# Redrawn instruction order, and one product of layer 1 cut from 128 to 16 columns

**Trace summary.** How to read it: one execution, slowest core, us unless ns; L and a number is a source line. 1 busy time by engine, 2 the same in 40 slices (tenths; PEclk the granted TensorE clock), 3 DMA queues, 4 the chain that set the end, 5 groups by cost and what they waited for, 6 DMA issues and landing times.

```text
span 784.8 us, 24088 instructions; the slowest of 8 cores (769.5 to 784.8 us)
## 1 busy us (share of the span) xinstructions
PE 683.8 (87%) x8527; PEld 491.9 (63%) x8611; DVE 557.7 (71%) x1282; ACT 476.8 (61%) x929; POOL 229.4 (29%) x290
## 2 busy tenths in 40 slices
...
GB/s 183 189 172 122 28 26 146 29 155 52 116 180 3 176 56 56 49 110 82 169 151 154 192 191 125 56 129 151 127 127 137 75 116 97 129 76 175 42 43 81
...
## 3 DMA queue, kind: packets, MB, share of 16 engines
...
...
## 4 chain that ended last, share of the span: by engine, by line
PE 47%; DMA 22%; issue 10%; DVE 10%; ACT 7%; SPq 1%; POOL 1%; DVEq 0%; ACTq 0%; POOLq 0%
PE psb L633 13%; PE psb L628 9%; DMA hd<-t_hx 8%; PE psb L658 7%; DMA yp<-t_EA 4%; PE psb L981 3%; DMA rd<-t_EA 3%; DMA t_EA<-hd 3%; DMA t_Wab<-wab 2%; DVE t_EA L1367 2%; PE psb L845 2%; PE psb L830 1%; PE psb L1046 1%; DMA t_hx<-xp 1%; PE psb L716 1%
## 5 line engine op out<-in xcount | busy, mean ns | idle before, releaser
L1367 DVE SCALAR_TENSOR_TENSOR t_EA<-psb,t_par,t_EA 128x256 f32<-128x256 f32 x288 | 119.7, 474 | 3.3 <-ACT t_EA L1117 3.1
L658 PE MATMUL psb<-t_EA,t_Wab 128*128 128x259 bf16 x768 | 101.7, 281 | 4.9 <-DVE t_R L1530 0.7
L658 PEld LDWEIGHTS psb<-t_EA,t_Wab 128*128 128x128 bf16 x768 | 73.2, 100 | 23.5 <-issue 10.0
L633 PE MATMUL psb<-t_Wab,t_EA 128*128 128x512 bf16 (+3 forms) x392 | 81.8, 353 | 4.5 <-DMA t_Wab<-wab 2.0
L628 PE MATMUL psb<-t_EA,t_Wab 128*128 128x128 bf16 (+1 forms) x1088 | 66.4, 219 | 1.5 <-ACT t_EA L1165 0.6
L628 PE MATMUL psb<-t_xb,t_Wab 128*128 128x128 bf16 (+1 forms) x1088 | 65.8, 220 | 0.0
L628 PEld LDWEIGHTS psb<-t_EA,t_Wab 128*128 128x128 bf16 x1088 | 62.2, 98 | 4.4 <-issue 3.0
L628 PEld LDWEIGHTS psb<-t_xb,t_Wab 128*128 128x128 bf16 x1088 | 62.0, 99 | 1.9
L633 PE MATMUL psb<-t_Wab,t_xb 128*128 128x512 bf16 (+1 forms) x255 | 61.2, 383 | 1.8 <-issue 1.1
L633 PEld LDWEIGHTS psb<-t_Wab,t_EA 128*128 128x128 bf16 (+1 forms) x408 | 39.1, 101 | 36.0 <-issue 7.9
L1165 ACT ACTIVATE t_EA<-psb,t_negM 128x512 bf16<-128x512 f32 (+2 forms) x72 | 45.5, 659 | 18.5 <-PE psb L716 16.1
...
## 6 DMA issues: line engine op xcount, KB each, us to landing
...
```

What stands on the lines that cost most here:

```text
L633: i = e.matmul(bank[b][0:NT, 0:n], lhsT=xT[:, k, 0:NT], rhs=W[:, k, 0:n], start=(k == 0), stop=(k == 7))
L658: i = e.matmul(bank[b][:, 0:259], lhsT=WC(c)[:, j, k, :], rhs=XT[u % 2][:, k, :], start=(k == 0), stop=(k == 7))
L1367: e.scalar_tensor_tensor(out=yv[k % 4], in0=bank[bk][:, r:r + 256], scalar=w, in1=yv[k % 4], op0=ALU.mult, op1=ALU.add).then_inc(dve_tap)
```

**Old kernel.**

| what | value |
|---|---|
| time, median of 3 | 786.86 us (784.66 to 787.73) |
| profiled execution | 786.43 us, span 784.8 us on the slowest core |
| spans of the eight cores | 769.5 to 784.8 us |
| TensorE matmul busy | 683.8 us (87%) |
| VectorE busy | 557.7 us (71%) |
| ScalarE busy | 476.8 us (61%) |
| GpSimd busy | 229.4 us (29%) |
| granted TensorE clock, mean of the slowest core | 0.973 of full speed |
| chain that ended last | PE 47%, DMA 22%, issue 10%, DVE 10%, ACT 7% |

**Task.**

```python
# layer 0, per 64-token block
sol = lax.linalg.triangular_solve(a_mat, rhs, left_side=True, lower=True, unit_diagonal=True)
...
# layer 1
POOL_SIZES = (2, 4, 8, 16)
for gi, w in enumerate(POOL_SIZES):
    cols = slice(gi * C_GROUP, (gi + 1) * C_GROUP)
    lo = cs[:, POOL_HIST + 1 - w:POOL_HIST + 1 - w + T, cols]
    cnt = jnp.minimum(pos[POOL_HIST:] + 1, w).astype(f32)
    means.append((hi[..., cols] - lo) / cnt[None, :, None])
pooled = jnp.concatenate(means, axis=-1) - u.astype(f32)
```

**Change tried.** The tables of all five engines (ORDER_PE, and those of ScalarE, VectorE, GpSimd and SyncE) are replaced by newly drawn ones. They hold the same steps in another order, and TensorE's steps write other PSUM banks. They were drawn with a count of each change between matmuls on 128x128 tiles and on 64x64 tiles. Apart from that, EP's product with the rows of the tile before covers the first 16 of 128 output positions.

```diff
 ORDER_PE = """
...
-AS.3.0.1:7 NB.5:3 SK.1:2 DG.1.1:4 NB.6:2 PC.2.2.3:6 DK.1.0:37 DK.1.1:42 SO:3 AC.1:7 PQ.5:4 PK.5:2 AV.2.1:0 L1.1:6 AS.3.1.0:3
-AS.3.1.1:0 LR.1.2:6 SK.2:3 LX.1.2:07 AV.3.0:6 AT.4:0 LR.1.4:3 PQ.6:7 LX.1.4:63 PC.3.0.0:4 LR.1.8:2 SK.3:1 PC.3.0.1:6 PC.3.0.2:3
-LX.1.8:12 LR.1.16:0 PC.3.0.3:1 AS.4.0.0:2 AS.4.0.1:5 PK.6:0 PC.3.1.0:4 LX.1.16:62 LR.1.32:6 AV.3.1:3 PC.3.1.1:2 PC.3.1.2:1
-LX.1.32:56 G.3.0:5 LC1.1:6 PC.3.1.3:4 AC.2:2 PC.3.2.0:3 LC2.1:7 DT.2.0:6 G.4.0:0 DW.1.0:2 DW.1.1:7 PC.3.2.1:1 AV.4.0:4 DT.2.1:6
...
+AS.3.0.0:0 AS.3.0.1:6 DG.1.1:7 AS.3.1.0:4 PC.2.2.3:0 DK.1.0:65 SK.1:7 DK.1.1:26 DV.1:5 AS.3.1.1:4 AV.2.1:2 L1.1:6 PQ.5:4 AT.4:5
+PQ.6:6 AS.4.0.0:3 LR.1.2:0 AC.2:5 SK.2:7 PK.5:2 AV.3.0:7 LX.1.2:03 LR.1.4:0 LX.1.4:73 SK.3:0 PC.3.0.0:5 SO:7 LR.1.8:3 AS.4.0.1:0
+PC.3.0.1:4 LX.1.8:23 PC.3.0.2:7 PC.3.0.3:2 LR.1.16:3 PC.3.1.0:5 LX.1.16:04 LR.1.32:3 PK.6:0 AV.3.1:4 LX.1.32:72 PC.3.1.1:3 G.3.0:1
+LC1.1:7 PC.3.1.2:2 AV.4.0:4 LC2.1:7 PC.3.1.3:5 PC.3.2.0:3 PC.3.2.1:4 G.4.0:7 DT.2.0:2 DT.2.1:5 DW.1.0:6 DW.1.1:0 G.3.1:2
...
@@ -1022,7 +1023,7 @@
                         i = e.matmul(out, lhsT=cu[:, cc], rhs=blo[:, ch // 2, :], start=False, stop=True)
                     else:
                         e.matmul(out, lhsT=cu[:, cc], rhs=bcur[:, ch // 2, :], start=True, stop=False)
-                        i = e.matmul(out, lhsT=pr[:, cc], rhs=bprev[:, ch // 2, :], start=False, stop=True)
+                        i = e.matmul(bank[b][:, c * NT:c * NT + 16], lhsT=pr[:, cc], rhs=bprev[:, ch // 2, 0:16], start=False, stop=True)
                 i.then_inc(pe_p1)
                 free[b] = (act_p1, 2 * q + n + 1)
```

More of the change, by code:

```diff
@@ L62 @@
[L62 to L65, removed]
@@ L106 @@
[L106 to L108 removed]
+NB.0:0 PC.0.0.0:1 PQ.0:2 NB.1:3 NB.2:4 PK.0:5 MX:6 PC.1.0.0:7 PC.1.0.1:0 PC.1.0.2:1 PQ.1:3 PC.1.0.3:4 PK.1:6 PQ.2:7 MY:0
@@ new lines @@
+PC.0.1.0:2 PC.1.1.0:5 PC.1.1.1:3 PC.1.1.2:2 PK.2:6 PC.1.1.3:0 AT.0:1 DT.0.0:4 PC.0.2.0:4 PC.1.2.0:1 AS.0.0.0:5 DY2.0:3 AS.0.0.1:7
+AS.0.0.2:5 AS.0.0.3:6 AS.0.0.4:7 G.0.0:5 AV.0.0:2 NB.3:6 AS.0.1.0:0 AS.0.1.1:7 AS.0.1.2:3 AS.0.1.3:0 AS.0.1.4:4 PC.1.2.1:7 G.0.1:3
+DG.0.0:2 PC.1.2.2:0 AT.1:4 AV.0.1:2 AT.2:6 PC.1.2.3:5 G.1.0:4 AS.1.0.0:2 AS.1.1.0:1 PQ.3:7 NB.4:0 DK.0.0:25 PK.3:1 DV.0:0 L1.0:2
+PC.2.0.0:6 AV.1.0:5 LR.0.2:3 PC.2.0.1:0 PC.2.0.2:2 PC.2.0.3:4 LX.0.2:35 LR.0.4:6 PC.2.1.0:3 AV.1.1:5 PQ.4:0 PK.4:2 LX.0.4:46
@@ new lines @@
+AC.0:7 PC.2.1.1:1 LR.0.8:4 AS.2.0.0:6 DT.1.0:5 LX.0.8:34 DW.0.0:7 G.2.0:4 PC.2.1.2:6 PC.2.1.3:3 DT.1.1:1 AS.2.0.1:5 AV.2.0:0
+PC.2.2.0:2 AS.2.1.0:1 AT.3:5 PC.2.2.1:0 DY2.1:6 PC.2.2.2:3 AS.2.1.1:6 G.1.1:4 SW:16 DG.1.0:7 G.2.1:1 SK.0:6 NB.5:7 AC.1:2 NB.6:5
+AS.3.0.0:0 AS.3.0.1:6 DG.1.1:7 AS.3.1.0:4 PC.2.2.3:0 DK.1.0:65 SK.1:7 DK.1.1:26 DV.1:5 AS.3.1.1:4 AV.2.1:2 L1.1:6 PQ.5:4 AT.4:5
+PQ.6:6 AS.4.0.0:3 LR.1.2:0 AC.2:5 SK.2:7 PK.5:2 AV.3.0:7 LX.1.2:03 LR.1.4:0 LX.1.4:73 SK.3:0 PC.3.0.0:5 SO:7 LR.1.8:3 AS.4.0.1:0
@@ new lines @@
+PC.3.0.1:4 LX.1.8:23 PC.3.0.2:7 PC.3.0.3:2 LR.1.16:3 PC.3.1.0:5 LX.1.16:04 LR.1.32:3 PK.6:0 AV.3.1:4 LX.1.32:72 PC.3.1.1:3 G.3.0:1
+LC1.1:7 PC.3.1.2:2 AV.4.0:4 LC2.1:7 PC.3.1.3:5 PC.3.2.0:3 PC.3.2.1:4 G.4.0:7 DT.2.0:2 DT.2.1:5 DW.1.0:6 DW.1.1:0 G.3.1:2
+AS.4.1.0:1 AS.4.1.1:6 SA.1.0:03 AC.3:5 G.4.1:4 SB.1.0:16 AT.5:5 NB.7:0 PC.3.2.2:3 NB.8:7 PC.3.2.3:1 AS.5.0.0:6 SA.1.1:05 AV.4.1:7
+DG.2.0:5 AS.5.0.1:7 AS.5.1.0:6 DY2.2:0 AV.5.0:7 PQ.7:3 DG.2.1:6 SB.1.1:10 AS.5.1.1:7 PK.7:2 AT.6:5 DK.2.0:61 DK.2.1:06 PC.4.0.0:1
@@ new lines @@
+PC.4.0.1:5 L1.2:0 AS.6.0.0:7 DV.2:6 AS.6.0.1:4 AS.6.1.0:0 LR.2.2:7 OC.0.0:4 PC.4.0.2:1 LX.2.2:57 AV.5.1:0 LR.2.4:5 AS.6.1.1:7
+G.5.0:4 LX.2.4:67 PC.4.0.3:5 PC.4.1.0:3 AV.6.0:2 LR.2.8:6 PC.4.1.1:7 PC.4.1.2:0 AC.4:4 AT.7:6 LX.2.8:15 G.6.0:4 PC.4.1.3:2
+PC.4.2.0:6 PC.4.2.1:1 LR.2.16:5 AC.5:3 G.5.1:7 PC.4.2.2:3 PC.4.2.3:0 G.6.1:2 PQ.8:5 LX.2.16:46 LR.2.32:1 AS.7.0.0:4 NB.9:6 NB.10:3
+LX.2.32:01 PK.8:4 AS.7.0.1:6 AS.7.1.0:0 LC1.2:1 OC.1.0:3 PC.5.0.0:7 PC.5.0.1:6 DT.3.0:1 LC2.2:3 G.7.0:0 PC.5.0.2:2 DW.2.0:7
@@ new lines @@
+DW.2.1:6 PC.5.0.3:3 AV.6.1:5 PC.5.1.0:4 PC.5.1.1:1 DT.3.1:7 PQ.9:6 AS.7.1.1:5 SA.2.0:27 SB.2.0:32 PK.9:5 AC.6:7 G.8.0:3 AT.8:2
+O.0.0:7 DY2.3:2 PC.5.1.2:4 PC.5.1.3:1 AV.7.0:2 DG.3.0:0 G.7.1:6 DK.3.0:50 AS.8.0.0:7 AS.8.0.1:2 AS.8.1.0:3 DG.3.1:7 PQ.10:5
+DK.3.1:07 AS.8.1.1:2 AV.7.1:3 AT.9:4 SA.2.1:12 DV.3:3 L1.3:0 PC.5.2.0:7 LR.3.2:4 AS.9.0.0:1 AS.9.0.1:3 AS.9.1.0:0 AV.8.0:6
+PC.5.2.1:4 LX.3.2:21 SB.2.1:36 LR.3.4:0 G.8.1:2 LX.3.4:13 AV.8.1:6 NB.11:0 NB.12:1 LR.3.8:7 PC.5.2.2:3 PC.5.2.3:4 AS.9.1.1:0
@@ new lines @@
+G.9.0:7 LX.3.8:10 LR.3.16:3 AV.9.0:1 AC.7:4 PK.10:0 LX.3.16:63 PC.6.0.0:4 LR.3.32:6 PC.6.0.1:1 LX.3.32:32 LC1.3:6 PC.6.0.2:3
+AV.9.1:2 PC.6.0.3:6 LC2.3:7 AT.10:5 PC.6.1.0:0 DW.3.0:4 AC.8:1 DT.4.0:7 DT.4.1:2 DW.3.1:5 PC.6.1.1:1 AS.10.0.0:4 G.10.0:5 PQ.11:7
+PK.11:3 PC.6.1.2:6 PC.6.1.3:4 AS.10.0.1:2 G.9.1:0 G.10.1:1 NB.13:2 NB.14:5 AS.10.1.0:0 AS.10.1.1:7 AC.9:3 G.11.0:1 AV.10.0:2
+AT.11:6 DY2.4:4 PC.6.2.0:0 DG.4.0:2 PC.6.2.1:6 AS.11.0.0:4 AS.11.0.1:3 PQ.12:7 PK.12:5 PC.6.2.2:4 DK.4.0:30 PC.6.2.3:6 PQ.13:2
@@ new lines @@
+DG.4.1:1 AS.11.1.0:3 PC.7.0.0:0 AS.11.1.1:1 PC.7.0.1:4 DK.4.1:67 AV.10.1:5 PK.13:3 AT.12:6 L1.4:7 PC.7.0.2:1 PC.7.0.3:0
+AS.12.0.0:6 LR.4.2:4 AC.10:7 AS.12.0.1:5 AV.11.0:6 LX.4.2:47 PQ.14:5 AS.12.1.0:4 LR.4.4:7 PC.7.1.0:1 PC.7.1.1:0 AV.11.1:4
+PC.7.1.2:7 LX.4.4:62 PC.7.1.3:3 LR.4.8:6 AS.12.1.1:2 PC.7.2.0:4 PC.7.2.1:6 LX.4.8:21 PK.14:0 LR.4.16:2 G.12.0:1 LX.4.16:27
+PC.7.2.2:3 PC.7.2.3:2 DV.4:7 AT.13:4 G.11.1:6 G.12.1:1 NB.15:7 O.0.1:4 O.1.0:3 LR.4.32:2 NB.16:4 OC.1.1:7 PQ.15:6 AS.13.0.0:5
+AV.12.0:0 PK.15:4 AV.12.1:3 PC.8.0.0:5 PC.8.0.1:7 AC.11:0 PQ.16:2 O.1.1:3 PC.8.0.2:1 PC.8.0.3:0 SA.3.0:64 AS.13.0.1:5 AS.13.1.0:7
@@ new lines @@
+AS.13.1.1:6 G.13.0:3 SB.3.0:45 AV.13.0:7 OC.2.0:6 AT.14:1 PC.8.1.0:0 AC.12:4 PK.16:5 PC.8.1.1:6 AV.13.1:4 G.14.0:1 G.13.1:7
+O.2.0:3 AS.14.0.0:4 AS.14.0.1:0 SA.3.1:62 PC.8.1.2:4 AS.14.1.0:5 PC.8.1.3:6 PC.8.2.0:2 PC.8.2.1:0 AS.14.1.1:3 G.14.1:1 AT.15:4
+O.2.1:6 LX.4.32:52 OC.2.1:4 G.15.0:0 SB.3.1:75 AS.15.0.0:2 PC.8.2.2:6 AV.14.0:3 LC1.4:7 AV.14.1:5 PC.8.2.3:2 AS.15.0.1:4 AC.13:1
+AS.15.1.0:7 AS.15.1.1:3 G.16.0:1 AT.16:5 O.3.0:4 LC2.4:0 DT.5.0:7 AC.14:3 DT.5.1:6 DW.4.0:5 AV.15.0:2 DW.4.1:0 G.15.1:3
@@ new lines @@
+AS.16.0.0:7 SA.4.0:54 AS.16.0.1:2 AV.15.1:6 O.3.1:7 AV.16.0:4 AS.16.1.0:2 G.16.1:5 DY2.5:6 SB.4.0:14 OC.3.0:0 O.4.0:7 DG.5.0:2
+O.4.1:6 DG.5.1:1 DK.5.0:47 DK.5.1:02 O.5.0:3 SA.4.1:14 AS.16.1.1:7 L1.5:0 SB.4.1:21 E2.0:4 LR.5.2:7 O.5.1:0 LX.5.2:21 AV.16.1:7
+DV.5:4 EU.0.0:2 LR.5.4:1 EU.0.1:4 LX.5.4:57 EG.0.0:1 LR.5.8:6 E2.1:5 EG.0.1:7 LX.5.8:32 EP.0.0:6 OC.3.1:5 EU.1.0:3 LR.5.16:2
+EU.1.1:5 LX.5.16:61 EP.0.1:2 EP.1.0:4 EM.0.0:7 LR.5.32:3 EM.0.1:6 O.6.0:1 EO.0.0:2 LX.5.32:74 E2.2:6 EO.0.1:3 LC1.5:5 OC.4.0:7
@@ new lines @@
+DT.6.0:4 DT.6.1:6 LC2.5:2 EU.2.0:3 DW.5.0:5 DW.5.1:2 EU.2.1:0 EM.1.0:4 EG.1.0:1 O.6.1:7 O.7.0:6 DY2.6:3 EP.1.1:0 EG.1.1:5 EG.2.0:2
+SA.5.0:31 O.7.1:4 OC.4.1:7 EM.1.1:6 E2.3:3 DG.6.0:0 EG.2.1:7 DK.6.0:15 O.8.0:2 SB.5.0:60 EO.1.0:3 DG.6.1:1 EO.1.1:5 DK.6.1:60
+EU.3.0:1 EP.2.0:6 L1.6:0 O.8.1:4 EP.2.1:2 LR.6.2:6 EM.2.0:3 EG.3.0:5 EM.2.1:0 LX.6.2:21 EP.3.0:3 AC.15:6 SA.5.1:72 LR.6.4:0
+EO.2.0:1 LX.6.4:70 EO.2.1:2 SB.5.1:70 EG.3.1:3 OC.5.0:7 LR.6.8:0 EU.3.1:6 E2.4:0 LX.6.8:71 O.9.0:6 AC.16:2 EP.3.1:7 LR.6.16:0
@@ new lines @@
+EU.4.0:1 LX.6.16:04 EU.4.1:6 DV.6:0 LR.6.32:2 EG.4.0:4 LX.6.32:10 E2.5:2 EG.4.1:5 EM.3.0:1 EM.3.1:0 LC1.6:2 EU.5.0:6 LC2.6:7
+EO.3.0:3 EO.3.1:1 OC.5.1:2 DT.7.0:0 EP.4.0:7 DW.6.0:6 DW.6.1:4 EP.4.1:3 DT.7.1:1 O.9.1:2 O.10.0:5 EU.5.1:0 SA.6.0:64 EG.5.0:1
+DY2.7:6 O.10.1:4 SB.6.0:73 E2.6:6 EM.4.0:2 EM.4.1:5 EG.5.1:7 DK.7.0:03 DG.7.0:6 EU.6.0:2 DG.7.1:5 EP.5.0:6 EO.4.0:1 EG.6.0:5
+DK.7.1:62 EP.5.1:0 EO.4.1:3 SA.6.1:76 L1.7:0 DV.7:2 SB.6.1:14 LR.7.2:7 EG.6.1:3 OC.6.0:0 LX.7.2:27 EM.5.0:6 EM.5.1:1 LR.7.4:4
@@ new lines @@
+O.11.0:2 LX.7.4:07 EU.6.1:6 LR.7.8:4 O.11.1:1 E2.7:0 EO.5.0:7 EO.5.1:4 LX.7.8:20 EU.7.0:7 EP.6.0:4 EP.6.1:2 LR.7.16:5 EG.7.0:0
+LX.7.16:67 EG.7.1:4 LR.7.32:2 OC.6.1:5 EU.7.1:1 LX.7.32:67 O.12.0:2 LC1.7:5 EM.6.0:3 DT.8.0:6 LC2.7:7 EM.6.1:1 O.12.1:2 EO.6.0:5
+DW.7.0:3 DW.7.1:7 E2.8:1 DT.8.1:0 EP.7.0:4 EO.6.1:6 EP.7.1:1 EU.8.0:0 EU.8.1:4 DY2.8:5 EG.8.0:6 EM.7.0:1 EM.7.1:0 EG.8.1:3
+SA.7.0:52 EO.7.0:7 DG.8.0:1 SB.7.0:02 EO.7.1:4 E2.9:5 EP.8.0:7 EP.8.1:0 SA.7.1:21 EM.8.0:4 EU.9.0:7 EM.8.1:5 DG.8.1:0 EG.9.0:6
@@ new lines @@
+DK.8.0:34 DK.8.1:50 EO.8.0:1 EO.8.1:3 EU.9.1:4 SB.7.1:50 L1.8:1 E2.10:2 OC.7.0:6 EG.9.1:5 LR.8.2:0 EU.10.0:1 LX.8.2:26 EU.10.1:3
+O.13.0:0 O.13.1:2 EG.10.0:6 LR.8.4:7 EP.9.0:4 OC.7.1:1 EP.9.1:0 LX.8.4:53 EM.9.0:7 EM.9.1:4 LR.8.8:1 O.14.0:0 DV.8:2 LX.8.8:53
+EP.10.0:7 E2.11:1 EP.10.1:5 O.14.1:2 LR.8.16:3 EO.9.0:7 LX.8.16:45 EO.9.1:1 LR.8.32:3 EG.10.1:6 EM.10.0:0 EM.10.1:7 LX.8.32:45
+EU.11.0:1 EU.11.1:2 LC1.8:3 EG.11.0:0 LC2.8:4 EO.10.0:5 EO.10.1:6 DW.8.0:7 E2.12:3 EG.11.1:4 SA.8.0:12 DW.8.1:7 EP.11.0:3
@@ new lines @@
+EP.11.1:0 SB.8.0:51 EU.12.0:2 SA.8.1:75 EG.12.0:3 EG.12.1:0 EM.11.0:1 OC.8.0:6 EU.12.1:4 EM.11.1:7 SB.8.1:63 O.15.0:5 O.15.1:1
```

(49 more changed lines are left out.)

213 lines of the change are left out of this document (63 added, 150 removed).

**Estimate beforehand.** The prediction took TensorE to set the pace in layer 1. From 786.9 us it took 2 us for the narrow product, 1 for fewer tile-size changes and 1 for the redraw: about 783 us, range 771 to 793.

**After the run.** Change in run time: +0.46%.

| what | before | after |
|---|---|---|
| time, median of 20 runs | 786.88 us | 790.55 us |
| ratio | | 1.0046, 95% interval 1.0027 to 1.0066 |
| profiled execution | 786.43 us | 786.4 us |
| spans of the eight cores | 769.5 to 784.8 us | 772.4 to 784.8 us |
| TensorE busy, slowest core | 683.8 us | 688.1 us |

A forecast was written before the change was run, and what follows sets the result against it.

The forecast's parts named there:

- TensorE sets the pace in layer 1: Layer 1, late in the run: TensorE matmuls busy 95.35 of 100 us, VectorE 57.46, so TensorE time saved is nearly all gained.
- The narrow product gives back 4 to 25 ns a matmul: EP's 120 matmuls cut from 128 to 16 columns: 0.5 to 3 us saved in all, taken as 2 us.
- Counting changes of tile size brings little: TensorE's order: about 210 changes at 0.1 us, 21 us; four or five more pairs side by side, 0.2 us each, save 1 us.
- The redraw moves waits on all engines: New order tables: idle time they could close, small in layer 1, larger in layer 0; 1 us gain, wide spread.
- The strongest way to be slower: TensorE groups right behind those they depend on: twelve waits of 0.8 us, about 793 us; slower by over 0.5% had chance 0.18.

**Why the prediction was wrong.**

The main cause of the measured outcome, 790.55 us against 786.88 us, is one load in SyncE's redrawn order. The load of tile 3's attention rows stands behind a residual store whose landing SyncE must await; TensorE then waits 9.0 to 12.4 us for it on seven of eight cores, at about 411 us, and on the slowest core the granted clock behind the wait is 0.50 from 420 to 425 us. With that load alone moved ahead in the order the kernel took 782.9 us, ratio 0.9949 to the kernel before, where the change as made has 1.0046: 7.6 us from one entry of one table.

The prediction gave 783 us, from 771 to 793, and the gain did not come; 790.55 us lies inside the range, on the other side of the kernel before. Point by point:

- **TensorE sets the pace in layer 1, so time taken off it is gained there.** TensorE is busy 98.19 of 100 us from 600 to 700 us after the change and was 95.35 before. Whether time taken off it is gained stays open: with the narrow product alone and the old tables the kernel took a ratio of 0.9983 (0.9952 to 1.0015), and that interval holds both no gain and the whole 3.5 us.
- **The narrow product gives back 4 to 25 ns a matmul, 2 us in all.** On TensorE the matmuls did get shorter, by more than was assumed: a pair of products takes 83 ns, not 112 ns, so 29 ns each and 3.5 us for 120, just above the upper bound. That bound came from 64 columns at 31 ns; 16 columns hold the engine 27 to 29 ns, hardly less. In the kernel's time the middle of the measurement is 1.3 us. The Trainium skill, page "TensorE: Matmul & The Clock Gate", section "Wait — 56ns, not 53.3ns?", puts the least distance of two starts at about 25 ns however few the columns; the trace's 27 to 29 ns agree with such a floor.
- **Counting changes of tile size brings little: about 210 changes of 0.1 us, four or five more pairs side by side, 1 us.** Nearly so: the tables hold 212 changes before and 208 after, two more pairs side by side, 0.4 us. The price of a change stayed 0.1 us.
- **The redraw moves waits on all engines, has no price in the rows, and brings 1 us.** This step failed: it gave the redraw a gain of 1 us without a reason, and left out the order of the DMA issues. Against the narrow product alone the change as made is 1.0046 / 0.9983 = 1.0063, so the redraw cost about 5 us where 1 us of gain was put, and moving the one late load takes back more than that. The hint was there: the old SyncE table has the load of tile 3's attention rows ahead of tile 2's residual steps, the new one behind them, and in the trace of before SyncE waited 32 times, 119.5 us in all and up to 15.6 us at once, for its residual stores. The prediction weighed TensorE's table and no other. With the load put back ahead, the new tables and the wide product took a ratio of 0.9966 (0.9933 to 1.0000), about 2.7 us less than before, so the rest of the redraw was no loss. Its middle is a small gain like the one that was forecast; that it is a gain is not shown.
- **The strongest way to be slower: products put right behind those they depend on wait for VectorE, twelve times 0.8 us.** The sum, 9.6 us, was near the real wait by chance, and the mechanism was another: one wait of about 10 us for a DMA, not many short ones for an engine. In the stretch of that wait, 395 to 445 us, the slowest core's list of TensorE waits has this one entry and none for VectorE. Over the whole run, in the mean of the eight cores, TensorE's waits for VectorE even fell from 32.9 to 29.0 us and those for ScalarE from 35.7 to 29.6 us; those for DMA rose from 11.0 to 24.5 us.

Two rivals were tried beside these. One is a cost spread over all the new tables; it falls, as moving one load takes back all of the loss and more. The other is the slow landing of that load. Alone it is not the cause: in the run with the load moved ahead it still took 9.8 us to land, and TensorE did not wait for it. Yet it is part of the price: with the neighbouring 1 MB weight load issued 27 us later the wait for the attention rows fell to 2.5 to 6.3 us, though the kernel then met another standstill (6.3 to 9.1 us) where that weight load slowed a later residual store to 9.9 us, and took a ratio of 1.0075.
